# Down matrices by column halves, a peeled last set and a final combine by halves

## What was changed

- The down matrices are laid out in HBM and in the ring so that their left 512 columns come first. Each down product is now two products of 4 x 4 calls of 128 columns, one into bank 6 and one into bank 4, where it was 4 x 4 calls of 256 columns into bank 6. Their results are copied in two steps, with semaphores of their own.
- In each of the 14 loop sets, the last matrix (the down matrix of the fourth expert) is loaded with two DMAs of 1 MB.
- TensorE's loop runs 13 sets; the last set is written out after it, without gathers for a next set, and with the turn of `pick_gated` ahead of the turn of `hidden`. The number of turns is a third count that VectorE makes in the routing.
- The final combine, the additions and the stores go by halves: all four tiles of the left columns, then all four of the right. The left ones are issued after the last down product's right half.

```diff
+                if n == SET_LOADS - 1:
+                    sp.dma_start(held[:, 0:PIECE // 2], matrix[:, 0:PIECE // 2]).then_inc(half_down_in, 16)
+                    sp.dma_start(held[:, PIECE // 2:PIECE], matrix[:, PIECE // 2:PIECE]
+                                 ).then_inc(loop_in[n % LOOP_RING], 16)
+                    return
...
+                    def gather_next():
+                        if final:
+                            pe.sem_inc(gather_psum, 1)
+                            return
...
                     if not (first_set and e == 0):
                         gather_next()
+                    if e == SET - 1 and final:
+                        turn_spread()
                     pe.wait_ge(hidden_done, done + 1)
+                    pe.wait_ge(y_done_act, done + 1)
+                    pe.wait_ge(y_done_dve, done + 1)
                     tr(bank[4][:, 0:P], hidden, ident).then_inc(hiddenT_psum, 1)
+                    if e == SET - 1 and not final:
+                        turn_spread()
                     pe.wait_ge(hiddenT_done, done + 1)
-                    for j in range(FQ):
-                        for q in range(4):
-                            last = mm(bank[6][SLOTS * q:SLOTS * (q + 1), 0:256], hiddenT[:, SLOTS * j:SLOTS * (j + 1)],
-                                      held_at(n_down)[:, j * D + q * 256:j * D + (q + 1) * 256],
-                                      start=(j == 0), stop=(j == FQ - 1))
-                    last.then_inc(down_psum, 1)
+                    for half in range(2):
+                        if e == SET - 1 and not first_turn and half == 0:
+                            pe.wait_ge(half_down_in, past * 16 + 16)
+                        else:
+                            wait_landed(n_down)
+                        for j in range(FQ):
+                            for q in range(4):
+                                at = half * (PIECE // 2) + j * 512 + q * P
+                                last = mm(y_psum(half, q), hiddenT[:, SLOTS * j:SLOTS * (j + 1)],
+                                          held_at(n_down)[:, at:at + P], start=(j == 0), stop=(j == FQ - 1))
+                        last.then_inc((down_first, down_psum)[half], 1)
+                    if final and e == SET - 1:
+                        pe.wait_ge(spread_done, sets + 2)
+                        pe.wait_ge(xT_done, done + 1 + SET)
+                        pe.wait_ge(y_first_act, done + 1)
+                        pe.wait_ge(y_first_dve, done + 1)
+                        final_combine(0)
...
-            with pe.Fori(RING // SET, passes * 2) as s:
-                set_pass(s, False)
+            loop_sets = pe.value_load(counts_i[0:1, 2:3], ...)
+            with pe.Fori(0, loop_sets) as s:
+                set_pass(s + RING // SET, False, s)
+            set_pass(loop_sets + RING // SET, False, loop_sets, True)
             pe.wait_ge(y_done_act, passes * ITER + 1)
             pe.wait_ge(y_done_dve, passes * ITER + 1)
...
+            final_combine(1)
...
+                    for half in range(2):
+                        act.wait_ge((down_first, down_psum)[half], done + 1)
+                        for q in range(2):
+                            last = fn(y_place(e, 1 - b, half, q), y_psum(half, q), ACT.Copy)
+                        last.then_inc((y_first_act, y_done_act)[half], 1)
...
+            ve.tensor_scalar(counts_i[:, 2:3], rounds_f, float(2 * ITERS), -1.0 - RING // SET, ALU.mult, ALU.add)
```

More of the change, by code:

```diff
@@ L281, in trunk @@
         rounds_f = rview(1)
-        counts_i = ctx.enter_context(nc.sbuf_tensor("counts_i", [P, 2], I32))
+        counts_i = ctx.enter_context(nc.sbuf_tensor("counts_i", [P, 3], I32))
         earlier_bf = const("earlier").bitcast(BF16)
@@ L387, in trunk @@
         down_psum = sem("down_psum")
+        down_first = sem("down_first")
+        half_down_in = sem("half_down_in")
+        y_first_act = sem("y_first_act")
+        y_first_dve = sem("y_first_dve")
         y_done_act = sem("y_done_act")
@@ L436, in final_bank, with y_place, y_psum @@
         def final_bank(t, half):
-            return (2 * t + half + 2) % 8
+            return ((2, 3, 7, 0), (1, 5, 6, 4))[half][t]
+        def y_place(e, at, half, q):
+            return y_rows[SLOTS * e:SLOTS * (e + 1), at, half * 512 + q * P:half * 512 + (q + 1) * P]
+        def y_psum(half, q):
+            return bank[(6, 4)[half]][SLOTS * q:SLOTS * (q + 1), 0:P]
         def mix_bank(g, i, half):
@@ L525, in load_loop @@
             def load_loop(n, first_expert):
+                if n == SET_LOADS - 1:
+                    held, matrix = ring[:, LOOP_AT[n % LOOP_RING], :], source(n, first_expert + matrix_of(n)[0])
+                    sp.dma_start(held[:, 0:PIECE // 2], matrix[:, 0:PIECE // 2]).then_inc(half_down_in, 16)
+                    sp.dma_start(held[:, PIECE // 2:PIECE], matrix[:, PIECE // 2:PIECE]
+                                 ).then_inc(loop_in[n % LOOP_RING], 16)
+                    return
                 sp.dma_start(ring[:, LOOP_AT[n % LOOP_RING], :], source(n, first_expert + matrix_of(n)[0])
@@ L575, in _ @@
                         load_set(s * SET, r * EXPERTS + s * SET)
-            for t in range(TILES):
-                for half in range(2):
+            for half in range(2):
+                for t in range(TILES):
                     columns = slice(half * 512, (half + 1) * 512)
-                    sp.wait_ge(added, rounds * (2 * EXPERTS) + (2 * t + half + 3))
+                    sp.wait_ge(added, rounds * (2 * EXPERTS) + (TILES * half + t + 3))
                     sp.dma_start(out[t * P:(t + 1) * P, columns], resid[:, t, columns]).then_inc(out_stored, 16)
@@ L866, in _, with final_combine, set_pass @@
             pe.wait_ge(first_half_in, 3 * 16)
-            def set_pass(sets, first_turn):
-                this, other = sets % 2, (sets + 1) % 2
+            def final_combine(half):
+                for t in range(TILES):
+                    combine(t, half, 0, to=final_bank(t, half))
+            def set_pass(sets, first_turn, past=0, final=False):
+                this, other = (1, 0) if final else (sets % 2, (sets + 1) % 2)
                 first_set = first_turn and sets == 0
@@ L883, in wait_landed @@
                         if not first_turn:
-                            pe.wait_ge(loop_in[n % LOOP_RING], (sets - RING // SET) * (16 * SET_LOADS // LOOP_RING)
-                                       + 16 * (n // LOOP_RING + 1))
+                            pe.wait_ge(loop_in[n % LOOP_RING],
+                                       past * (16 * SET_LOADS // LOOP_RING) + 16 * (n // LOOP_RING + 1))
                         elif piece_at(n) == OUTSIDE:
@@ L914, in set_pass, with turn_spread @@
                                 combine(e, half, this, to=COMBINE_BANK[half])
+                    def turn_spread():
+                        pe.wait_ge(pickg_done, sets + 1)
+                        pe.wait_ge(added, done * 2 + 4)
+                        for t in range(TILES):
+                            last = tr(bank[5][:, t * P:(t + 1) * P], pick_gated[:, t, :], ident)
+                        last.then_inc(spread_psum, 1)
                     def gather_next():
+                        if final:
+                            pe.sem_inc(gather_psum, 1)
+                            return
                         if e == 0:
@@ L933, in set_pass @@
-                    pe.wait_ge(hiddenT_done, done + 1)
-                    wait_landed(n_down)
                     pe.wait_ge(y_done_act, done + 1)
                     pe.wait_ge(y_done_dve, done + 1)
-                    for j in range(FQ):
-                        for q in range(4):
-                            last = mm(bank[6][SLOTS * q:SLOTS * (q + 1), 0:256], hiddenT[:, SLOTS * j:SLOTS * (j + 1)],
-                                      held_at(n_down)[:, j * D + q * 256:j * D + (q + 1) * 256],
-                                      start=(j == 0), stop=(j == FQ - 1))
@@ L942, in set_pass @@
-                    last.then_inc(down_psum, 1)
+                    tr(bank[4][:, 0:P], hidden, ident).then_inc(hiddenT_psum, 1)
+                    if e == SET - 1 and not final:
+                        turn_spread()
+                    pe.wait_ge(hiddenT_done, done + 1)
+                    for half in range(2):
[9 more added lines that the diff above has]
+                        last.then_inc((down_first, down_psum)[half], 1)
@@ L947, in _ @@
                 set_pass(s, True)
-            with pe.Fori(RING // SET, passes * 2) as s:
-                set_pass(s, False)
+            loop_sets = pe.value_load(counts_i[0:1, 2:3], min_val=2 * ITERS - 1 - RING // SET,
+                                      max_val=2 * ITERS * MAX_ROUNDS - 1 - RING // SET)
+            with pe.Fori(0, loop_sets) as s:
+                set_pass(s + RING // SET, False, s)
+            set_pass(loop_sets + RING // SET, False, loop_sets, True)
```

(14 more changed lines are left out.)

## The computation

```python
x = x + dilated_attention_mixer(rms_norm(x, norm_mix), ...)
h = rms_norm(x, norm_ffn)
# of 8 groups the best, in it the best 2 of 8 experts; gates by softmax
ys  = (silu(xb @ w_gate[e]) * (xb @ w_up[e])) @ w_down[e]      # 1024 -> 512 -> 1024, for each block of rows
out = zeros.at[row_tok].add(ys * row_gate[:, None])
x   = x + out
```

## The kernel as it stood

| what | value |
|---|---|
| median of three runs | 1201.55 us |
| profiled execution | 1201.61 us, span 1199.8 us |
| TensorE busy, mean granted clock | 971.5 us (81%), 0.943 |
| VectorE / ScalarE busy | 397.7 us (33%) / 257.4 us (21%) |
| read from HBM | 424.62 MB; 426 to 429 GB/s in nearly every slice from 300 us to 1170 us |
| share of the chain of waits | DMA 63%, TensorE 32%, VectorE 2%, ScalarE 1% |
| L1141 ScalarE Silu, L1143 ScalarE copy of hiddenT | 277 ns each |
| L1487 VectorE product of hidden | 288 ns |
| L1498 / L1150 copies of 32x256 on VectorE / ScalarE | 424 / 373 ns |
| DMA from 1184 to 1187 us | 33 GB/s, and 0 from 1187 to 1190 us |
| store of 256 KB (eight) | median 2.0 us from issue to landing |

### One profiled run, no edit

One profiled execution on the slowest core, in us unless ns is written; L12 is line 12 of the kernel. 1 busy time (PEld: TensorE's weight loads), 2 busy tenths in 40 slices (PEclk: granted clock), 3 DMA queues, 4 the chain that ended last, 5 costly groups with the idle time before them and its releaser, 6 DMA issues.

```text
span 1199.8 us, 30287 instructions
## 1 busy us (share of the span) xinstructions
PE 971.5 (81%) x13366; PEld 720.3 (60%) x13366; DVE 397.7 (33%) x894; ACT 257.4 (21%) x632; POOL 91.7 (8%) x92
## 2 busy tenths in 40 slices
PE   9999999999887777777776777767777777777776
PEld 7887777777665555555554555545555555555554
DVE  5866446446322222222222222222222222222223
ACT  7546554453111010101111111101010101010100
POOL 0001443441000000000000000000000000000000
PEclk9999999999998898889989899898999898998989
DMA  8222224519999999999999999999999999999996
GB/s 318 101 70 71 71 80 202 211 71 374 428 426 426 426 428 429 429 429 428 429 428 428 429 428 429 428 429 428 428 428 428 428 429 428 428 428 428 428 428 261
DMA packets 36586, 427.33 MB, mean 356 GB/s; under 512 B 4032, under 2 KB 4160, under 8 KB 11584
## 3 DMA queue, kind: packets, MB, share of 16 engines
q1 hardware_dynamic: 36400, 426.47, 84.8%
q10 hardware_dynamic: 144, 0.26, 0.1%
HBM read 424.62 MB, written 2.10 MB: 356 GB/s over the span
## 4 chain that ended last, share of the span: by engine, by line
DMA 63%; PE 32%; DVE 2%; ACT 1%; issue 1%; SPq 0%; DVEq 0%
DMA ring<-w_gate 60%; PE bank L902 8%; PE bank L594 5%; PE bank L596 4%; PE bank L595 4%; DMA ring<-w_up 2%; PE bank L716 2%; PE bank L685 1%; PE bank L698 1%; PE bank L856 1%; PE bank L939 1%; PE bank L861 1%; PE bank L763 1%; PE bank L655 1%; ACT regions L1047 1%
## 5 line engine op out<-in xcount | busy, mean ns | idle before, releaser
L902 PE MATMUL bank<-ring,regions 128*32 128x128 f32 x8128 | 295.7, 306 | 185.8 <-DMA ring<-w_gate 163.9
L902 PEld LDWEIGHTS bank<-ring,regions 128*32 128x32 f32 x8128 | 254.1, 123 | 265.5 <-DMA ring<-w_gate 142.5
L1473 DVE TENSOR_TENSOR regions<-regions,bank 128x512 f32<-128x512 f32 x136 | 93.2, 687 | 355.7 <-PE bank L861 354.0
L939 PE MATMUL bank<-ring,regions 128*32 128x256 f32 x2048 | 123.8, 382 | 29.4 <-ACT regions L1143 26.4
L861 PE MATMUL bank<-regions 128*128 (+1 forms) x256 | 140.2, 675 | 1.3 <-DVE regions L1498 1.3
L1141 ACT ACTIVATE regions<-bank 128x128 f32<-128x128 f32 x64 | 17.7, 277 | 553.0 <-PE bank L902 553.0
L856 PE MATMUL bank<-regions 128*128 (+1 forms) x1024 | 131.5, 281 | 0.1
L856 PEld LDWEIGHTS bank<-regions 128*128 128x128 f32 x1024 | 119.2, 191 | 13.1 <-issue 12.9
L939 PEld LDWEIGHTS bank<-ring,regions 128*32 128x32 f32 x2048 | 66.0, 109 | 71.0 <-ACT regions L1143 43.2
L1498 DVE COPY regions<-bank 32x256 f32<-32x256 f32 x128 | 54.3, 424 | 113.5 <-PE bank L939 112.6
L1540 POOL TENSOR_TENSOR regions<-regions 128x512 f32<-128x512 f32 x17 | 18.2, 1068 | 879.7 <-PE bank L930 878.8
(11 more groups left out here) (171 smaller groups left out, 822.7 us busy)
## 6 DMA issues: line engine op xcount, KB each, us to landing
ring<-w_down SPq DMA_DIRECT2D x63, 2048.0 KB, 27.3
ring<-w_up SPq DMA_DIRECT2D x63, 2048.0 KB, 26.8
ring<-w_gate SPq DMA_DIRECT2D x62, 2048.0 KB, 26.1
ring<-w_pairs SPq DMA_DIRECT2D x24, 512.0 KB, 4.3
ring<-w_gate SPq DMA_DIRECT2D x4, 1024.0 KB, 7.4
ring<-w_pairs SPq DMA_DIRECT2D x8, 256.0 KB, 5.5
regions<-x SPq DMA_DIRECT2D x4, 512.0 KB, 11.1
ring<-w_pairs SPq DMA_DIRECT2D x2, 1024.0 KB, 6.0
```

The costliest lines, as they stand in the source:

```text
L902: last = mm(bank[2 + e % 2][SLOTS * j:SLOTS * (j + 1), what * P:(what + 1) * P], xT[:, 0, k, SLOTS * e:SLOTS * (e + 1)], held_at(n)[:, k * ...
L939: last = mm(bank[6][SLOTS * q:SLOTS * (q + 1), 0:256], hiddenT[:, SLOTS * j:SLOTS * (j + 1)], held_at(n_down)[:, j * D + q * 256:j * D + ( ...
L1473: return ve.tensor_tensor(part, part, bank[b][:, :], ALU.add)
```

## On the chip

Slower: a run takes 2.1% more time than it did.

| | before | after |
|---|---|---|
| median | 1201.44 us (5 runs) | 1226.9 us (1225.91 to 1227.85, 5 runs) |
| ratio, 95% interval | 1 | 1.0211 [1.0199, 1.0222] |
| span of the profiled execution | 1199.8 us | 1225.3 us |
| TensorE's mean granted clock, 440 to 1100 us | 0.92 | 0.88 |

The kernel became 2.1% slower. Of the page after, here are the row of GB/s in 40 slices and the DMA queues; before, the row of GB/s stood at 426 to 429 from the twelfth slice on, but for the last (261).

The account below looks back on a forecast made before the run. The stream of matrices was taken to bound the kernel up to the last up matrix, with an 18 us tail behind. About 2.35 us won, less DMAs, routing and stalls, left about 1.6 us: 1199.9 us, range 1198.7 to 1202.0 us.

Parts of the forecast that it names:

- the sum of what is given back: Whole kernel: 0.5 us for 14 more DMAs, some 0.1 us for routing, brief unsized stalls; about 1.6 us of gain left.
- the extra DMAs: Matrix stream: 14 more DMAs in a full stream, 1 MB loads running at rates like whole ones; 0.5 us for all.
- routing: VectorE's routing: the third count of loop turns delays it by some 0.1 us.
- new code for the last set can stall TensorE briefly: Last set, written out behind the loop: its new instructions can briefly stall TensorE; no separate size given.
- cost the same: Down products: cutting them into narrower calls leaves the time of the products themselves unchanged.
- The tail: After the last up product: no gather, down product 1.2 us earlier; left combines before last copies; about 2.35 us won together.
- the prediction's strongest rival: Last set idles more, so its products and combine run at low clock: tail 5 us longer, 1204.9 us; any slowdown over 0.2%: 0.11.

## Looking back

### Why the prediction was wrong

The forecast was 1199.9 us, the chance of slower by over 0.2% set at 0.11; measured were 1226.9 us, against 1201.44 us.

**The main cause: TensorE's loop no longer stayed on the chip.** Each down product was cut from 16 calls of 256 columns into 32 of 128. The loop body grew from 1494 to 1750 instructions and then lay across eight blocks of 256 instructions, where it had lain across seven. At every turn its instructions were brought again: about nine packets of 16 KB, TensorE idle for 6.4 and 3.2 us with no data and no semaphore named as what ended it, all DMA at 419 GB/s in place of 429. A turn of four experts took 60.79 us in place of 58.74 us, and the last gate matrix came 26.7 us late. Shown from both sides: the kernel before with nothing but the narrower calls took 1228.67 us (2.2% more); the kernel after with 108 harmless instructions put in at its start, so that the same loop lay across seven blocks, took 1202.96 us. And a loop of 1558 instructions, with three of the four down products of a set whole again, took 1202.04 us across seven blocks and 1218.14 us when code put ahead of it made it lie across eight.

**The step that failed** is the sum of what is given back: 0.5 us for the extra DMAs, 0.1 us for routing, and "new code for the last set can stall TensorE briefly", a term without a size. It saw new code only in the last set, which the change writes out behind the loop. What the loop gave back in place of this was about 2 us in each turn: over eleven turns the kernel fell behind by 22.5 us, from 3.8 to 26.4 us. That the products "cost the same" was right for TensorE's time (1.93 us before, 1.96 us after) and left out that a product cut in two is twice the instructions, inside a loop. The page before held the warning: 31 instruction packets of 256 instructions are 7936, and 14 turns of 1494 would be 20916. So the loop was brought once and then stayed, and a longer one might not. How near the limit was is not on that page. The Trainium skill, page "Runtime: NRT & Kernel Launch", section "Instruction fetch mechanics", states 128 KiB or 2048 instructions for TensorE, refilled in blocks of 16 KiB, 256 instructions. The traces agree with the block (2.42 MB in 148 packets; stalls at multiples of 256 instructions) and nearly with the size: a body within seven blocks stayed, one across eight was fetched again on every turn or on every second, though both bodies (1750 and 1558) are shorter than 2048. The same section says that a taken branch to a target outside a window of two pages forces a fetch; here the kernel before jumped back over 1494 instructions eleven times in 660 us without a packet, so for TensorE's loop the measurement decides against that.

**The tail was right.** The tail is what follows the last up product. Dropping the gather of rows for a next set and starting the left combines ahead of the last copies was put at 2.35 us; from the up product's end to the span's end it was 2.7 us less (16.4 to 13.7 us).

**The extra DMAs were sized too small.** 0.5 us was forecast for the 14 loads in two halves, from a rate that coarse slices showed unchanged. With three of the four down products whole, so that nothing is fetched in the loop, splitting the loads made the last gate matrix 1.7 us late in the traces, against the same kernel with one load; 1.3 us of it are there by 443 us, where two traces with whole loads and two with half loads lie 1.3 to 1.6 us apart. In the total the split costs nothing that shows (1202.04 and 1202.03 us); the unsplit kernel's last down product waits 1.63 us for its matrix.

**Even without the fetches nothing of a gain could be measured**: with three products whole the ratio was 1.0004, with the loop moved 1.0009, and both intervals hold 1. In the trace with three products whole the 2.7 us of the tail were used up by the later stream (last gate matrix 2.3 us late) and by a gate product that took 3.54 us at a granted clock of 0.53, in place of 1.96 us at 1.00, so that the up product began 0.5 us later behind it. The clock was the prediction's strongest rival, with the last gate, combine, up and down products all at low speed and 5 us lost. The traces show it in the last gate product and, in the kernel after, in the combine behind it (2.85 us in place of 1.98 us); the up and down products then ran at full speed (1.95 and 1.96 us). Whether the missing gathers made the gate product slow is not shown: in the kernel before, the gate products at 1147 and 1162 us took 3.16 and 3.37 us with all gathers in place.

### What to carry to other kernels

Count the instructions of a loop body before cutting calls in a loop into smaller ones: in these programs a float32 matrix product call is four instructions of TensorE. If the profile's instruction queue shows far fewer bytes than turns times body, the loop stays on the chip, and both a longer body and code put ahead of it can end that. When a loop is suddenly slow, look for idle time that ends in "issue" right behind the jump back and for packets on the instruction queue in the middle of the run. Moving the loop by some instructions, with nothing in it changed, tells this cause from one that lies in what the loop does.

### What the runs showed of the hardware

- A loop body of 1750 instructions on TensorE was fetched anew on each turn (98 packets in 660 us) or never (0 packets), by where it stood: 171 or 23 instructions into a block. Code that runs once, at the kernel's start, decides about 24 us.
- A body of 1558 instructions that starts 251 instructions into a block was fetched on every second turn only (48 packets, 1218.14 us). Why only every second is left open.
- The stream of matrices lost more than the fetched bytes: from 440 to 1100 us it moved 275.0 MB in place of 282.8 MB while 1.6 MB of instructions came, its packets taking 99.3% of the time. In the 10 us from 627 to 637 us, behind one stall, the rate was 390 GB/s. That the queue is thinned by the missing loads (none issued from 608.88 to 622.74 us) is an explanation that was argued, not tested.
